# A hybrid attention block in fp32: another order of a stage's steps, and the rotary swap copies ahead of the weight load in SyncE's queue

### What does this kernel compute?

```python
h = rms_norm(x, norm_g)                       # x: (1, 4096, 1024) float32
proj = jnp.einsum('bsd,de->bse', h, w_in)     # 1024 -> 5376
(qa, ka, va, za, qb, kb, vb, zb, ga, gb) = jnp.split(proj, split_pts, axis=-1)
qa, ka = partial_rope(qa, pos), partial_rope(ka, pos)   # first 16 of each 64 channels
ya = swa_sink_attention(qa, ka, va, sinks) * silu(za)   # own chunk of 64 + 1 back, 8 heads, 2 kv heads
yb = chunked_relpos_attention(qb, kb, vb, bias) * silu(zb)  # own chunk + 8 back, 8 heads
merged = sigmoid(ga + b0) * (ya @ w_br_a) + sigmoid(gb + b1) * (yb @ w_br_b)
out = rms_norm(x + merged @ w_out, final_g)
```

### What does the change do?

In the branch-B stages the scores and values of the next and the present stage are spread singly among the turns (they stood in pairs), and other turns go to DVE: T1, T3, T6, T9 where it was T0, T3, T6, T7. In SyncE's list the swap copies of a k or q tile of branch A are issued at that tile's job step. They were issued at the first quarter of the next tile, behind the load made there.

```diff
-B_OUT = (1, 0, 0, 1, 0, 0, 1, 1, 0, 0, 0)
+B_OUT = (0, 1, 0, 1, 0, 0, 1, 0, 0, 1, 0)
...
-B_BEATS = "F T0 F G T1 F H D T2 F T3 F V0 V1 S0 S1 T4 F E0 T5 F E1 T6 F T7 F V2 V3 S2 S3 T8 F E2 T9 F T10 E3 F V4 V5 V6"
+B_BEATS = "F T0 F G T1 F H D T2 F T3 F V0 V1 S0 T4 F T5 E0 F T6 V2 S1 F T7 E1 F T8 V3 S2 F T9 E2 V4 S3 T10 F E3 F V5 V6"
...
                 for step in PLAN:
                     if step[0] == "mm" and step[2] == 0 and not (last and step[1] + 2 >= NW):
                         load_w(b, step[1] + 2)
-                    if step[0] == "mm" and step[2] == 0 and step[1]:
-                        name, idx = TILES[step[1] - 1]
-                        if name in ("k", "q") and idx < PAIRS:
-                            swap(b, ("job", name, idx))
-                    if step == ("scores", ORDER[-1], 0) and not last:
+                    elif step[0] == "job" and step[1] in ("k", "q") and step[2] < PAIRS:
+                        swap(b, step)
+                    elif step == ("scores", ORDER[-1], 0) and not last:
```

### What does the profiler show before the change?

The page is one execution under the profiler, slowest core; times in us unless marked ns, Lnnn a source line. Parts: engine busy times, 40 slices in busy tenths (PEclk is TensorE's granted clock), DMA queues, the critical chain, the costliest instruction groups (busy, mean ns, idle before and its releaser), DMA issues.

```text
span 3304.6 us, 48009 instructions
## 1 busy us (share of the span) xinstructions
PE 3247.2 (98%) x16248; PEld 2491.4 (75%) x16248; DVE 1366.8 (41%) x2936; ACT 1397.8 (42%) x2929; POOL 1457.4 (44%) x1216
## 2 busy tenths in 40 slices
PE   7999999999999999999999999999999999999998
PEld 6777877778777787777877778777787777877776
DVE  3562345513455134551345513455134551345512
ACT  3543344433444334453344534444344443444432
POOL 5434463344633445334453344533445334553244
PEclk9999999999999999999999999999999999999999
DMA  4222432225322243122431224322253122432123
GB/s 162 66 65 90 172 105 60 65 83 173 107 59 65 87 168 111 59 65 84 168 110 60 64 84 173 105 60 64 86 173 103 60 64 90 172 99 60 58 90 115
DMA packets 100218, 322.25 MB, mean 98 GB/s; under 512 B 11248, under 2 KB 27760, under 8 KB 97776
## 3 DMA queue, kind: packets, MB, share of 16 engines
q1 hardware_dynamic: 99952, 318.90, 29.9%
HBM read 299.45 MB, written 16.78 MB: 96 GB/s over the span
## 4 chain that ended last, share of the span: by engine, by line
PE 92%; DVE 3%; issue 2%; ACT 1%; DMA 1%; POOL 0%; ACTq 0%; SPq 0%; DVEq 0%; POOLq 0%
PE acc L947 16%; PE acc L949 16%; PE acc L948 15%; PE ps_o L1042 6%; PE ps_pt L1011 6%; PE sc L991 4%; PE sc L947 4%; PE sc L949 4%; PE sc L948 4%; PE sc L982 2%; PE sc L891 2%; PE sc L889 2%; PE sc L890 2%; PE sc L914 1%; PE acc L1051 1%
## 5 line engine op out<-in xcount | busy, mean ns | idle before, releaser
L770 POOL TENSOR_TENSOR w_lo<-w_raw,w_hi 128x512 fp32r<-128x512 f32 x928 | 1199.2, 1299 | 1766.2 <-ACT w_hi L1090 1765.4
L947 PE MATMUL acc<-h_hi,w_hi 128*128 128x512 f32 x2432 | 1007.7, 414 | 0.0
L949 PE MATMUL acc<-h_hi,w_lo 128*128 128x512 f32 x2432 | 952.6, 392 | 0.0
L948 PE MATMUL acc<-h_lo,w_hi 128*128 128x512 f32 x2432 | 949.6, 390 | 0.0
L1090 ACT ACTIVATE w_hi<-w_raw 128x512 fp32r<-128x512 f32 x928 | 577.3, 625 | 426.0 <-DMA w_raw<-w 119.5
L947 PEld LDWEIGHTS acc<-h_hi,w_hi 128*128 128x128 f32 x2432 | 457.1, 188 | 130.7 <-issue 56.3
L949 PEld LDWEIGHTS acc<-h_hi,w_lo 128*128 128x128 f32 x2432 | 456.4, 188 | 101.2
L948 PEld LDWEIGHTS acc<-h_lo,w_hi 128*128 128x128 f32 x2432 | 458.8, 189 | 74.5
L1178 ACT ACTIVATE probs_b<-sc,negm 128x640 f32<-128x640 f32 x256 | 203.6, 796 | 372.0 <-DVE negm L1294 371.3
L1185 ACT ACTIVATE probs_t<-ps_pt 128x512 f32<-128x512 f32 (+1 forms) x272 | 154.5, 568 | 333.2 <-PE ps_pt L1011 333.2
L1319 DVE SCALAR_TENSOR_TENSOR part<-th,sc 128x512 f32<-128x512 f32 x64 | 43.9, 686 | 449.1 <-PE sc L949 449.1
(11 more groups left out here) (135 smaller groups left out, 3884.3 us busy)
## 6 DMA issues: line engine op xcount, KB each, us to landing
w_raw<-w SPq DMA_DIRECT2D x464, 512.0 KB, 3.5
rows<-x SPq DMA_DIRECT2D x36, 512.0 KB, 7.7
xt<-x_t SPq DMA_DIRECT2D x16, 1024.0 KB, 9.3
out<-rows SPq DMA_DIRECT2D x32, 512.0 KB, 2.8
x_in<-x SPq DMA_DIRECT2D x28, 512.0 KB, 5.4
cs<-rope_tab SPq DMA_DIRECT2D x8, 512.0 KB, 4.3
rot<-pre SPq DMA_DIRECT2D x160, 16.0 KB
bias<-near SPq DMA_DIRECT2D x1, 1024.0 KB, 13.6
```

What stands on the lines that cost most here:

```text
L770: pool.tensor_tensor(w_lo[n % 2][:, c], w_raw[n % 2][:, c], w_hi[n % 2][:, c].bitcast(FP32), ALU.subtract).then_inc(w_split, 1)
L947: pe.matmul(dst[:, :], hi, src_hi[:, k, :], start=begin, stop=False)
L948: pe.matmul(dst[:, :], hi, src_lo[:, k, :], start=False, stop=False)
L949: mm = pe.matmul(dst[:, :], lo, src_hi[:, k, :], start=False, stop=end)
```

### How fast was the old version?

| | before |
|---|---|
| time, median of 3 (range) | 3304.34 us (3303.87 to 3306.4) |
| profiled execution: its own time / its span | 3306.4 us / 3304.6 us |
| TensorE matmul busy | 3247.2 us (98%) |
| ScalarE / DVE / GpSimd busy | 1397.8 / 1366.8 / 1457.4 us |
| DMA, mean | 98 GB/s |
| w_raw load, 512 KB, x464: median, issue to landing | 3.5 us |
| ScalarE's idle time ahead of the w_hi splits that a w_raw load ended | 119.5 us |
| granted clock of TensorE | 0.998 |

### What happened to the run time?

Run time went up by 2.4%.

The changed kernel takes 3384.28 us (median; 3381.95 to 3385.15) against 3304.59 us before in the same comparison: 79.7 us slower, ratio 1.024, interval 1.0222 to 1.0257. The forecast was 3333 us, at most 3346. The direction was right and the size was not.

What follows compares the result with a forecast made beforehand. TensorE, busy 98% of the span, was taken to bound the kernel. 3304 us plus 36 for longer waits for "turned" minus 7 for the branch-B stages gave 3333 us, range 3314 to 3346.

Steps and rivals of the forecast that it cites:

- the chain through the lead: SyncE's queue: swaps ahead of loads delay k4, q4, then "turned"; TensorE waits 4.5 us more in 8 blocks, 36 us.
- the later swaps: SyncE's queue: swaps of q1 to q3 delay loads too, but tiles last about twice as long there; nothing counted.
- adds to the end almost one for one: TensorE, busy 98% of the span: any wait of it lengthens the kernel by almost the same time.
- the stages' new order: Branch-B stages: spreading scores and values, with other turns for DVE, removes waits for probs_t; net 7 us off.
- the price of a switch: Branch-B stages: values and scores in more, shorter groups; each extra switch costs "a little", no separate size given.
- The copying engines: Branch-B stages: the new order gives DVE other turns to copy; counted within the net 7 us off, not separately.

### Why was the prediction right in direction and wrong in size?

**Main cause.** The change put the swap copies of k0 and q0, which wait for an eviction, ahead of 512 KB weight loads in SyncE's in-order queue, and ScalarE in order waits for those loads ahead of evictions that TensorE needs. With this reordering alone the kernel took 3357.44 us, 52.4 more than before; with the whole change and only the eviction of v0 moved ahead of the split that waits (ScalarE's copy of the loaded tile into w_hi), it took 3334.33 us, 50 less than after. The other 27.5 us come from the new order of the branch-B stages with its copying engines, which alone took 3332.49 us: it changes the shape of TensorE's weights more often, at 0.14 to 0.20 us a change. The measured time lies 51 us above the forecast, 16.7 us of it in what follows a stall and 34.5 us in the stages' order (27.5 up where the forecast took 7 off).

**Right: the chain through the lead.** The prediction followed swap, load, split and eviction through two tiles and had TensorE wait for "turned" (the evicted v0) 4.5 us longer in each of 8 blocks, 36 us. Measured: TensorE's wait for it went from 5.5 to 41.2 us with the reordering alone, 35.7 more. The landings took 3.75 us, where 3.5 was the median on the page. That the later swaps would cost nothing held too: with the reordering alone every attention stage took what it took before, 28.1 us in branch A and 26.97 in the third stage of branch B.

**Mis-sized: what a stall costs.** The step that a wait of TensorE "adds to the end almost one for one" was too small: a stall cost its own length and half as much again. The lead, the start of each block, lost 2.1 us a block beside the stall, 16.7 us in all. Ahead of the stall the granted clock was 1.00; in the 4 us behind a stall of 5 us it was 0.50, and matmuls of 512 columns started 0.43 us apart and not 0.23. After the whole change 4 to 12 weight matmuls started at the longer spacing, by block; before, none. The mean clock fell from 0.998 to 0.992; it was 0.998 with the eviction of v0 moved ahead, and with the new order of the stages alone. The Trainium skill, "TensorE: Matmul & The Clock Gate", Part 1, calls the throttled clock the default state, which activity releases; the trace agrees, 0.50 behind the stall and 1.00 where TensorE had been at work.

**Wrong: the stages' new order.** The prediction took 7 us off, since fewer waits for copied probabilities would outweigh "a little" for each switch between groups. The time went the other way, 27.5 us up. The waits did shrink, from 21.0 to 15.1 us, and the largest two, 9.7 and 7.3 us, went to 4.2 and 1.7. But these are waits of the weight loads; the matmuls' own waits for these copies were 10.1 us before, 0.8 where the load waited 7.3, so that there was little to win, and they went to 7.4. The failed step is the price of a switch, which was not worked out though the trace before showed it. TensorE's weight loads stand idle when the shape of the weights changes: full 128 by 128 for weight tiles and turns, 128 by 64 for values, 64 by 128 for scores. In the trace before, a pair of scores is entered and left so (idle before in brackets):

```profile
1443.60 0.20 PEld L1042 LDWEIGHTS ps_o<-probs_t,v_b 128*64 128x64 f32 x4 [0.37 <-issue]
...
1445.06 0.63 PEld L982 LDWEIGHTS sc<-k_a,q 64*128 64x128 f32 x8 [0.60 <-issue]
1445.91 0.42 PEld L1011 LDWEIGHTS ps_pt<-ident,probs_b 128*128 128x128 f32 x4 [0.22 <-issue]
```

and in the trace after, a single score behind a single value group costs the same gaps:

```profile
1481.02 0.20 PEld L1040 LDWEIGHTS ps_o<-probs_t,v_b 128*64 128x64 f32 x4 [0.17 <-issue]
1481.82 0.30 PEld L980 LDWEIGHTS sc<-k_a,q 64*128 64x128 f32 x4 [0.60 <-issue]
1482.35 0.19 PEld L945 LDWEIGHTS acc<-h_hi,w_hi 128*128 128x128 f32 x1 [0.22 <-issue]
```

The new order has 14 such changes in a stage where the old one had 8, and the third branch-B stage of a block grew from 26.98 to 28.11 us: 0.19 us for each. Taking two scores out of their pairs in the kernel before, with nothing else changed, made 12 of them and 27.79 us, 0.20 us each, and cost 19.8 us. The second stage of a block grew like the third; the first grew by 0.75 us only, as a wait of 0.35 us for a copied turn went away there. Over the 24 stages with scores that is 24 us. The fourth, without scores, has 10 changes where it had 6 and grew by 0.55 us, 4 us in eight blocks, 0.14 us for each change. Together that is the 27.5 measured, within a microsecond.

A run meant to test the price by 12 changes, the new order with its scores in pairs, came out at 3368.23 us, as VectorE's copy of a turn then stood behind the shaping of two score tiles and TensorE waited for it. So the count of changes rests on the two orders above and on the traces. The Trainium skill, "TensorEngine Tiling (Array Packing)", Key Properties, says: "Mode switching requires drain". The gaps at the changes, 0.17 to 0.81 us in a stage after, agree; no run here looks into the array itself.

**The copying engines** were taken as part of the same small gain. In the old order the new division alone cost 17.8 us, since VectorE (DVE) then copies turn T9 behind the shaping of two score tiles and T10 waits; there the turns' weight loads waited 24.2 us for VectorE's copies (3.7 before), in the new order 4.9 us. By the traces it is no part of the main cause. The new order with the old division, or with yet another, was not run.

### What carries over to other kernels?

When a DMA that waits for a semaphore is moved ahead of a load in an in-order queue, follow the late load to the engine that waits for it, and then to what stands behind it in that engine's own order; there the time was lost, and one step moved there gave it back. Count a stall of TensorE with the matmuls behind it that run at the lower clock (here 2.1 us on top of each stall of 5 us). Before a schedule is spread out to hide short waits, count the changes of the weights' shape in it: here each cost 0.14 to 0.20 us net, and six more in a stage outweighed the waits they hid. And read the waits of the matmuls beside those of the weight loads: not all of the latter hold TensorE up (here 7.3 us of the loads' waits for VectorE's copies held the matmuls for 0.8).

### What did the runs show of the hardware that I had not expected?

Weights of another shape weren't loaded under the running matmuls. Between full 128 by 128 loads the views print no gap, and at a change to 128 by 64 or 64 by 128 weights and back 0.17 to 0.81 us of idle time. In the third branch-B stage after, each of the 14 loads at a change began 0.07 us before the end that the profile models for the last matmul ahead of it; every load of an unchanged shape began at least 0.27 us before. Behind a stall of 5 us the granted clock was 0.50, while behind those of the lead before, 0.69 us, it stayed at 1.00. And the queue of SyncE took 0.63 us to issue one 16 KB swap copy, more than the 0.33 us of most 512 KB weight loads: four of them delay what stands behind by 2.7 us.
